# Weight slots of the last feed-forward tiles, a later bias-table load, and an earlier last modulation column in a decoder layer on eight cores

### What is the reference?

```python
def reference(x, c, w_ada, ...):
    mod = (silu(c) @ w_ada + b_ada).reshape(B, 9, 1, D)          # nine columns of 2048
    h = modulate(rms_norm(x, g_ffn1), mod[:, 0], mod[:, 1])
    x = x + 0.5 * mod[:, 2] * swiglu(h, w_ffn1_gu, w_ffn1_down)  # D_FF = 5632

    h = modulate(rms_norm(x, g_mix), mod[:, 3], mod[:, 4])
    u_pool, q, k, v, ga, gb = split(h @ w_in)
    y_pool = multiscale_pool(u_pool, pool_mix, pool_scale) @ w_pool_up
    y_attn = swa_sink_attention(q, k, v, q_gain, k_gain, sinks, rel_bias) @ w_attn_up
    merged = sigmoid(ga) * y_pool + sigmoid(gb) * y_attn
    x = x + mod[:, 5] * (merged @ w_o)

    h = modulate(rms_norm(x, g_ffn2), mod[:, 6], mod[:, 7])
    x = x + 0.5 * mod[:, 8] * swiglu(h, w_ffn2_gu, w_ffn2_down)
    return x
```

### Which lines change?

Three edits. The planner's rule of which kind of free slot a tile takes is altered for the last tiles of feed-forward 1 (gate and up tiles from 38 on, down tiles 30 to 35). The first bias table is loaded after the eighth query block is projected, and not right behind the sink table. The 16 tiles of the last modulation column (8) are taken in the first six gate pairs, four in each of the first two and two in each of the next four, instead of two in each of eight pairs; VectorE reads the column after pair 6 instead of pair 7.

```diff
@@ plan_ring, issue
-            if extra and phase_of(tag) == phase and phase in ("f1", "f2"):
+            lent = extra and phase_of(tag) == phase and phase in ("f1", "f2")
+            late = tag[0] == "f1" and tag[2] >= 2 * (NG - LAG + 1) - 2 * LAG * (tag[1] == "d") and not (
+                tag[1] == "d" and tag[2] >= 2 * (NG - LAG))
+            if lent and not (late and free):
                 s = extra.pop(0)
             elif free:
                 s = free.pop(0)
@@ build_program
+    ADA8 = {0: (0, 1), 1: (2, 3), 2: (4,), 3: (5,), 4: (6,), 5: (7,)}
@@ pe
         for mp in range(8):
             gates(mp)
-            ada(8, mp)
+            for cb in ADA8.get(mp, ()):
+                ada(8, cb)
             if 1 <= mp <= OUT:
                 output(mp - 1)
@@ vector
             gates(mp)
-            if mp == 7:
+            if mp == 6:
                 mods(8)
@@ gpsimd
-            load_ada(8, mp)
+            for cb in ADA8.get(mp, ()):
+                load_ada(8, cb)
@@ sync
         e.dma_start(out=esink, in_=sink_d).then_inc(*up("lds", 0, 16))
         for v in range(2):
+            if v == 0:
+                e.wait_ge(*at("proj", ("q", 3, 1)))
             if v:
```

### What did one profiled run look like?

The page is one execution under the profiler, slowest core; times in us unless marked ns, Lnnn a source line. Parts: engine busy times, 40 slices in busy tenths (PEclk is TensorE's granted clock), DMA queues, the critical chain, the costliest instruction groups (busy, mean ns, idle before and its releaser), DMA issues.

```text
span 2961.2 us, 45655 instructions; the slowest of 8 cores (2952.8 to 2961.2 us)
## 1 busy us (share of the span) xinstructions
PE 2728.5 (92%) x16166; PEld 1405.2 (47%) x16166; DVE 1395.3 (47%) x2316; ACT 420.9 (14%) x708; POOL 303.8 (10%) x531
## 2 busy tenths in 40 slices
PE   0499999999999999895779999988999999999999
PEld 0256666666666664452344334443444444444444
DVE  0211556555655654524332554425155555555554
ACT  1310000000000001555321000015000000000000
POOL 1111010101000000005210000010000000000000
PEclk9889999999999999995789999999999999999999
DMA  9988676756464652445664544473444434444452
GB/s 207 177 139 131 104 109 106 116 85 102 79 105 78 95 88 42 79 72 103 104 108 86 100 86 80 85 121 58 84 73 72 78 68 83 81 76 71 72 86 114
DMA packets 76824, 281.48 MB, mean 95 GB/s; under 512 B 8640, under 2 KB 9280, under 8 KB 76352
## 3 DMA queue, kind: packets, MB, share of 16 engines
q0 software_dynamic: 71280, 257.98, 53.0%
q1 hardware_dynamic: 5328, 20.60, 2.0%
HBM read 528.10 MB, written 8.39 MB: 181 GB/s over the span
## 4 chain that ended last, share of the span: by engine, by line
PE 89%; DMA 3%; DVE 2%; ACT 2%; issue 2%; another core or an unknown queue 1%; SPq 0%; POOL 0%; DVEq 0%; ACTq 0%; POOLq 0%
PE ps L380 43%; PE ps L358 26%; PE ps L567 8%; PE ps L446 5%; PE ps L571 4%; DMA xT_s<-xT 1%; PE ps L293 1%; PE ps L333 1%; PE ps L540 0%; ACT hT L654 0%; PE ps L346 0%; DMA ring<-w_q 0%; DVE tmpA L851 0%; ACT tmpA L757 0%
## 5 line engine op out<-in xcount | busy, mean ns | idle before, releaser
L380 PE MATMUL ps<-hT,ring 128*128 128x384 bf16 (+1 forms) x6944 | 1312.9, 348 | 9.6 <-ACT hT L654 9.6
L873 DVE SCALAR_TENSOR_TENSOR xT_s<-ps,der,xT_s 128x384 f32<-128x384 f32 (+1 forms) x1712 | 1031.1, 671 | 93.8 <-PE ps L358 92.7
L380 PEld LDWEIGHTS ps<-hT,ring 128*128 128x128 bf16 x6944 | 678.7, 98 | 609.7 <-issue 15.9
L358 PE MATMUL ps<-act,ring 128*128 128x384 bf16 (+2 forms) x3520 | 684.5, 348 | 4.5 <-DMA ring<-w_f_down 4.5
L894 DVE TENSOR_TENSOR act<-sg,ps 128x384 bf16<-128x384 f32 (+1 forms) x220 | 133.5, 608 | 862.2 <-PE ps L380 849.3
L358 PEld LDWEIGHTS ps<-act,ring 128*128 128x128 bf16 x3520 | 340.2, 98 | 315.3 <-issue 8.2
L685 ACT ACTIVATE sg<-ps 128x384 f32<-128x384 f32 (+1 forms) x220 | 117.1, 533 | 1693.0 <-PE ps L380 1692.6
L567 PE MATMUL ps<-hT,ring 128*128 128x512 bf16 x1024 | 233.2, 381 | 1.6 <-ACT mixedT L780 1.2
L1078 POOL DMA_DIRECT2D ring<-w_f_gu x176 | 92.9, 528 | 846.3 <-PE ps L380 677.1
L1032 DVE TENSOR_TENSOR tmpB<-tmpA,ps 128x512 f32<-128x512 f32 x64 | 44.0, 688 | 261.9 <-PE ps L571 249.4
L567 PEld LDWEIGHTS ps<-hT,ring 128*128 128x128 bf16 x1024 | 100.0, 98 | 125.0 <-issue 7.2
(11 more groups left out here) (99 smaller groups left out, 943.1 us busy)
## 6 DMA issues: line engine op xcount, KB each, us to landing
ring<-w_f_gu POOLq DMA_DIRECT2D x176, 512.0 KB, 7.8
ring<-w_ada POOLq DMA_DIRECT2D x144, 512.0 KB, 8.8
ring<-w_f_down POOLq DMA_DIRECT2D x88, 512.0 KB, 7.4
xT_s<-xT SPq DMA_DIRECT2D x16, 576.0 KB, 44.0
ring<-w_ga POOLq DMA_DIRECT2D x16, 512.0 KB, 7.3
ring<-w_up POOLq DMA_DIRECT2D x16, 512.0 KB, 6.9
ring<-w_gb POOLq DMA_DIRECT2D x16, 512.0 KB, 8.9
ring<-w_o POOLq DMA_DIRECT2D x16, 512.0 KB, 6.0
```

The lines of the kernel that those rows point to most:

```text
L358: o = e.matmul(banks[b][:, 0:n], t[:, m * 128:(m + 1) * 128], src, start=i == 0, stop=i == len(parts) - 1)
L380: o = e.matmul(banks[b][:, 0:n], tiles[part, j][:, kc, :], hT[:, kc, b0:b1], start=kc == 0, stop=kc == 15)
L873: e.scalar_tensor_tensor(out=xT[:, m, b0:b1], in0=banks[b][:, 0:b1 - b0], scalar=gate_v[gate][:, m:m + 1], in1=xT[:, m, b0:b1], op0=ALU.mu ...
```

### What were the times without the change?

| | |
|---|---|
| time, median of three runs | 2960.98 us |
| the profiled execution's own time | 2963.55 us |
| its span on the slowest core (core 3) | 2961.2 us |
| spans of the eight cores | 2952.8 to 2961.2 us |
| TensorE busy | 2728.5 us, 92% |
| VectorE / ScalarE / GpSimd busy | 47% / 14% / 10% |
| mean granted TensorE clock, core 3 | 0.964 of full speed |
| chain that ended last: TensorE / DMA | 89% / 3% |

### What was expected?

TensorE, busy for 92% of the span, was taken to bound the kernel, so only its waits could be won. The terms 3.5 + 8 + 2 - 1 = 12.5 us took 2960.98 to 2948.5 us, range 2941 to 2958.

### Did it help?

About level: a run takes 0.43% less time than it did.

The changed kernel took 2947.05 us (median of six runs), against 2960.37 us for the kernel before (six runs beside it), 13.3 us less. The ratio is 0.9957 with a 95% interval of 0.9942 to 0.9973, so 0.43% less, which is 12.7 us. The forecast was 2948.5 us, with a range of 2941 to 2958.

The account below looks back on a forecast made before the run.

Parts of the forecast that it names:

- the new rule for places changes nothing: Up to the end of feed-forward 1: the preference never has two places to choose from; query loads still issued at 1224.40 us.
- the deferred bias table gives back 3.5 us of the first query tile's landing: First query weights after feed-forward 1: without the bias table's bytes beside the loads, 3.5 of 6 us of contention are won.
- 8 of the 8.8 us of the output wait go: Output weights before feed-forward 2: last output tile gets the last ga tile's place, near 1965.5 not 1972; 8 us won.
- 2 us of slow clock go with the wait: Matmuls just after the output-weight wait: 24 took 7.39 us where 16 had taken 3.62; 2 us of slow clock go.
- four modulation tiles in each of the first two pairs cost 1 us: First two gate pairs: four modulation tiles each leave only one or two places for what follows; charged 1 us.
- The rival of a slower end, two new waits of about 9 us: First output group starved, key loads delayed: against about 10 us gain, ends near 2969 us; slower by over 2%: chance 0.02.

### Why was the prediction right?

The main cause of the gain is the release whose place the last output tile takes. With only the two modulation tiles of the last gate pair moved one pair earlier, the wait of 8.0 us for that tile was gone and the kernel took 2950.42 us in place of 2960.52, which is 10.1 of the 13.3 us. The second cause is the bias table's load: with it alone deferred the kernel took 2957.32 us, 3.2 us less.

- The step that the new rule for places changes nothing was right. Up to the end of feed-forward 1 the ring is always full, and each tile gets the one place that was just released, so a preference between kinds of place is never asked. With the rule alone the loads went to the same places in the same order, and the kernel took 2960.37 us. A planner can only choose if something leaves two places free at once.

- The step that the deferred bias table gives back 3.5 us of the first query tile's landing was right, a little high: the wait fell from 11.6 to 8.6 us. When the sink table was deferred too, it fell by another 1.6 us. Both tables are issued by SyncE on one queue and the weights by GpSimd on another. The queues are separate, and yet the tile that TensorE waits for landed later the more bytes of the tables left beside it; the bias table itself took 10.3 us beside the query loads and 6.6 us when it was issued later. The Trainium skill, in "DMA: Bandwidth & Descriptors", section "Queues, rings and completion order", says that each DMA engine takes turns between the queues that have work, a packet at a time. This case fits that, but it shows only that the loads delay one another, not the turns, nor whether it is the engines or the memory that they share.

- The step that 8 of the 8.8 us of the output wait go was right. The 8.8 us were core 3's wait; the mean of the cores was 8.0 us, and none kept over 0.4 us. The prediction took 7 us for the landing and so expected a rest of about 1 us; the tile landed in 5.0 to 6.2 us and was needed 6.15 us after its issue, and no rest was left. It fits by nearly nothing: on two of the eight cores the product started 0.3 and 0.4 us late. With one of the two tiles left in the last pair the wait was still 5.2 us and the kernel took 2958.41 us.

- The step that 2 us of slow clock go with the wait was right. The first 24 matmuls of the output product took 7.5 us before (mean of six cores) and 5.34 us after, 2.2 us less. After the change they start 0.216 us apart. The Trainium skill, in "TensorE: Matmul & The Clock Gate", section "Wait — 56ns, not 53.3ns?", gives 215.7 ns for 512 columns at 2.4 GHz and 426.7 ns at 1.2 GHz. The trace agrees: just behind the query wait of the kernel before the matmuls start 0.43 us apart. A shorter wait did not give any of this back: the query wait was 11.6, 8.6 and 7.05 us with two, one and no table beside the loads, and the first 80 matmuls behind it took 19.5, 19.3 and 19.3 us (means of the cores), where 80 starts at 0.216 us make 17.3.

- The step that four modulation tiles in each of the first two pairs cost 1 us was mis-sized: they cost nothing that can be seen. No core waited for a gate tile or a first w_o tile, and the whole column moved gained 10.3 us where the last pair's two tiles alone gained 10.1.

The sum with the measured terms is 3.0 + 8.0 + 2.2 - 0 = 13.2 us, against 13.3 between the medians and 12.7 by the ratio. The forecast terms 3.5, 8, 2 and -1 make 12.5. That this lies so near is in part luck: the table's term was 0.5 us too high, and the charge for the bursts took off 1 us that was never paid.

The rival of a slower end, two new waits of about 9 us, did not come about. The deferred table made nobody wait: it was issued at 1265.39 us, landed in 6.6 us and was first read some 60 us after its issue. (The profile puts 3.3 us of ScalarE's idle time before that first read down to the table, but it does so before the change too, and the table had landed long before in both.) The key loads landed in 5.4 us after the change and 6.1 us before.

### What carries over to other kernels?

In a ring that is loaded strictly in the order of use, count the releases back from the tile that ends a stage: with eight places, the fourteenth tile goes out at the sixth release, whichever tile that release frees. If a gap shows at a stage's first product, look for small loads between the last tiles of the old stage and the first of the new one, and move them where the ring has time to spare. And keep other loads away from the first tile of a stage: one on another queue that is not needed for a hundred microseconds, as the bias table here, should wait until the stage runs. Do not expect the slow clock behind a wait to shrink with the wait; here it went only where the wait went.

### What was not expected of the hardware?

The time from issue to landing of a 512 KB tile depended on the loads close to it, by more than the forecast of the run with one tile left allowed. As means of the eight cores the last w_o tile landed in 5.4 us with nothing issued for 13.8 us ahead of it and the next load 5.2 us behind, in 6.3 us with 5.2 us ahead and 1.7 us behind, and in 7.8 us with 1.7 us ahead and six loads from 0.55 us behind. The two sides were not told apart by a run.

The first query tile landed at different times on different cores. With no table beside it, it took 5.1 to 5.3 us on cores 1, 3, 4 and 7 and 6.6 to 7.3 us on cores 0, 2, 5 and 6, so one of each pair of neighbours (0 and 1, 2 and 3, and so on) was quick. In the kernel before it took 9.3 to 10.7 us on cores 0, 2, 5 and 7 and 11.2 to 11.8 us on the others, again one of each pair; elsewhere the split is less sharp. This would fit neighbours' loads meeting one another, which no run here tested. It is as large as what the sink table cost.
